# Another order of the steps of a period in the recurrence of a hybrid diffusion layer

## What was changed

Only the four lists of steps change; every step does what it did. OS stands behind X3 instead of X4. S1 stands ahead of cum, AV ahead of T3 and tr ahead of out; F1 is behind QMms, F2 ahead of Nt. On ScalarE AV comes ahead of tr and out. On VectorE ks comes ahead of F0, F1a before k0b instead of behind T2, S1 ahead of T2, kk ahead of T3, F2 ahead of Am. On GpSimd Fb comes ahead of TTp and kk.

```diff
--- before.py
+++ after.py
@@ -223,12 +223,12 @@
 SHIFT["bon"] = SHIFT["AV"] = 0
 SHIFT.update((f"{x}{l}", 0) for x in "XT" for l in range(LEVELS))
 
-ORDER_PE = ["ZU", "X0", "F1", "QMq", "T0", "QMms", "X1", "lora", "T1", "S0", "OL0", "X2", "cum", "S1", "T2", "OL1",
-            "X3", "AV", "out", "T3", "tr", "X4", "OS", "A", "T4", "Nt", "F2", "in"]
-ORDER_ACT = ["ZU", "X0", "X1", "tanh", "eW", "X2", "exps", "eT", "X3", "out", "tr", "AV", "X4", "F2"]
-ORDER_DVE = ["F0", "T0", "ks", "QM", "k0b", "bon", "T1", "S0", "b", "T2", "F1a", "S1", "til", "T3", "kk", "k0",
-             "F1b", "O", "kkb", "T4", "T0i", "Nt", "k0r", "Am", "in", "F2"]
-ORDER_POOL = ["bon", "F0", "TTp", "kk", "Fb", "Bb", "dP", "k0r"]
+ORDER_PE = ["ZU", "X0", "QMq", "T0", "QMms", "F1", "X1", "lora", "T1", "S0", "OL0", "X2", "S1", "cum", "T2", "OL1",
+            "X3", "OS", "AV", "T3", "tr", "out", "X4", "A", "T4", "F2", "Nt", "in"]
+ORDER_ACT = ["ZU", "X0", "X1", "tanh", "eW", "X2", "exps", "eT", "X3", "AV", "tr", "out", "X4", "F2"]
+ORDER_DVE = ["ks", "F0", "T0", "QM", "F1a", "k0b", "bon", "T1", "S0", "b", "S1", "T2", "til", "kk", "T3", "k0",
+            "F1b", "O", "kkb", "T4", "T0i", "Nt", "k0r", "F2", "Am", "in"]
+ORDER_POOL = ["bon", "F0", "Fb", "TTp", "kk", "Bb", "dP", "k0r"]
 
 
 def steps(order, u):
```

## The computation

```python
def wkv_scan(r, w, k, v, z, b, s0, reverse):      # 12 heads of 64
    def step(s, inp):
        r_t, w_t, k_t, v_t, z_t, b_t = inp
        sz = jnp.einsum('bhvk,bhk->bhv', s, z_t)
        s = s * w_t[:, :, None, :] + sz[..., None] * b_t[:, :, None, :] + v_t[..., None] * k_t[:, :, None, :]
        return s, jnp.einsum('bhvk,bhk->bhv', s, r_t)
    s_final, o = lax.scan(step, s0, xs, reverse=reverse)

kk = k_h * k_k;  kk = kk * lax.rsqrt(jnp.sum(kk * kk, axis=-1, keepdims=True) + L2_EPS)
o = o_f + o_b                                      # forward and backward scan
mu = jnp.mean(o, -1);  var = jnp.mean(jnp.square(o - mu), -1)
o = (o - mu) * lax.rsqrt(var + GN_EPS) * ln_g + ln_b + (bonus_f + bonus_b)
y_c = o * (jax.nn.sigmoid(xg) @ g_lora)
```

## Where the time went without the edit

| what | us |
| --- | --- |
| median of three runs | 2123.58 |
| the profiled execution, its span | 2125.8 |
| TensorE busy in the span | 2045.0 (96%) |
| VectorE busy | 1203.7 (57%) |
| ScalarE busy | 737.9 (35%) |
| GpSimd busy | 233.0 (11%) |
| level products of the recurrence, first and last start | 595.1 and 855.7 |

### Its profile

How to read it: one execution, slowest core, us unless ns; L and a number is a source line. 1 busy time by engine, 2 the same in 40 slices (tenths; PEclk the granted TensorE clock), 3 DMA queues, 4 the chain that set the end, 5 groups by cost and what they waited for, 6 DMA issues and landing times.

```text
span 2125.8 us, 41275 instructions
## 1 busy us (share of the span) xinstructions
PE 2045.0 (96%) x17678; PEld 1801.6 (85%) x17678; DVE 1203.7 (57%) x2074; ACT 737.9 (35%) x1298; POOL 233.0 (11%) x381
## 2 busy tenths in 40 slices
PE   5999999998889999998999999999999999999997
PEld 3579999876667878787999999999999998887886
DVE  2337648874758887544555555546546544445544
ACT  3232222222554554223423323323332333333333
POOL 1001000001235544100000000000000000000001
PEclk9999999999989999999999999999999999999999
DMA  9998767655010100743544444444444436434341
GB/s 364 362 346 297 270 236 279 236 212 164 2 34 8 31 4 15 269 146 105 173 163 149 154 149 149 161 141 149 168 134 150 157 120 242 134 124 133 119 139 60
DMA packets 206055, 342.85 MB, mean 161 GB/s; under 512 B 15997, under 2 KB 139699, under 8 KB 203760
## 3 DMA queue, kind: packets, MB, share of 16 engines
q1 hardware_dynamic: 194560, 301.59, 41.4%
q0 software_dynamic: 11312, 38.61, 4.9%
HBM read 332.62 MB, written 10.31 MB: 161 GB/s over the span
## 4 chain that ended last, share of the span: by engine, by line
PE 89%; DVE 4%; DMA 2%; ACT 2%; issue 2%; POOL 1%; SPq 0%; DVEq 0%; ACTq 0%; POOLq 0%
PE ps L889 25%; PE ps L891 25%; PE ps L890 25%; PE ps L928 2%; DMA ring<-in_w_mod_dram 2%; PE ps L1136 1%; PE ps L1144 1%; PE ps L1127 1%; PE ps L1261 1%; PE ps L1154 1%; PE ps L1225 0%; PE ps L1053 0%; PE ps L1067 0%; PE ps L1362 0%; PE ps L1228 0%
## 5 line engine op out<-in xcount | busy, mean ns | idle before, releaser
L1826 DVE TENSOR_TENSOR w_split<-ring,w_split 128x1024 fp32r<-128x1024 f32 (+1 forms) x392 | 476.7, 1219 | 538.3 <-ACT w_split L1478 536.8
L1478 ACT ACTIVATE w_split<-ring 128x1024 fp32r<-128x1024 f32 (+1 forms) x392 | 411.3, 1052 | 841.2 <-PE ps L891 764.1
L889 PE MATMUL ps<-h_split,w_split 128*128 128x384 f32 x1776 | 595.9, 336 | 0.4 <-DVE h_split L2281 0.4
L891 PE MATMUL ps<-h_split,w_split 128*128 128x384 f32 x1776 | 593.4, 334 | 0.0
L890 PE MATMUL ps<-h_split,w_split 128*128 128x384 f32 x1776 | 593.4, 334 | 0.0
L889 PEld LDWEIGHTS ps<-h_split,w_split 128*128 128x128 f32 x1776 | 333.3, 188 | 8.0 <-issue 8.0
L890 PEld LDWEIGHTS ps<-h_split,w_split 128*128 128x128 f32 x1776 | 333.4, 188 | 0.0
L891 PEld LDWEIGHTS ps<-h_split,w_split 128*128 128x128 f32 x1776 | 333.3, 188 | 0.0
L889 PE MATMUL ps<-w_split,h_split 128*128 128x512 f32 (+1 forms) x528 | 200.1, 379 | 0.1
L890 PE MATMUL ps<-w_split,h_split 128*128 128x512 f32 (+1 forms) x528 | 196.0, 371 | 0.0
L891 PE MATMUL ps<-w_split,h_split 128*128 128x512 f32 (+1 forms) x528 | 195.8, 371 | 0.0
(11 more groups left out here) (404 smaller groups left out, 2569.8 us busy)
## 6 DMA issues: line engine op xcount, KB each, us to landing
ring<-in_w_up_dram SPq DMA_DIRECT2D x88, 1024.0 KB, 4.9
ring<-in_w_in_dram SPq DMA_DIRECT2D x46, 1024.0 KB, 7.4
ring<-in_w_down_dram SPq DMA_DIRECT2D x44, 1024.0 KB, 5.5
ring<-in_w_mod_dram SPq DMA_DIRECT2D x64, 512.0 KB, 7.6
ring<-in_w_mod_dram SPq DMA_DIRECT2D x32, 1024.0 KB, 5.8
arena<-in_w_mod_dram POOLq DMA_DIRECT2D x32, 512.0 KB, 5.5
ring<-in_w_out_dram SPq DMA_DIRECT2D x16, 1024.0 KB, 5.5
consts<-in_w_mod_dram POOLq DMA_DIRECT2D x64, 256.0 KB, 4.5
```

The source lines that it names most:

```text
L889: mm(o_, lh, rh, start=start, stop=False)
L891: return mm(o_, ll, rh, start=False, stop=stop)
L1478: AC(wh[k % SPLITS][:, 0:width(n)], arrived(n), ACT.Copy).then_inc(s_hi, 1)
L1826: V.tensor_tensor(wl[k % SPLITS][:, 0:w], arrived(n), wh[k % SPLITS][:, 0:w].bitcast(F32), ALU.subtract).then_inc(s_lo, 1)
```

## Forecast, written ahead of the run

TensorE was taken to bound the recurrence, busy 230.28 of 240 us at full clock. Terms of -2 and +3, +1, -1 to +1 and nothing were summed to about +1 us on 2123.58: 2124.5 us, range 2117 to 2131 us.

## Measured

Change in run time: +0.21%.

The changed kernel took 2131.01 us (median of 22 runs, 2127.26 to 2134.1), the kernel before 2127.18 us (22 runs, 2120.98 to 2131.22; the 2123.58 us above was the median of the first three). The ratio is 1.0021, with a 95% interval of 1.0014 to 1.0028: slower by 3.0 to 6.0 us. The profiled execution's span was 2128.3 us against 2125.8 us.

What follows compares the result with a forecast made beforehand.

Steps and rivals of the forecast that it cites:

- The step of the prediction that failed: TensorE's list in the recurrence: moving S1 before cum was put at nothing, as TensorE's sum stays.
- The state outputs (OS) ahead of T3: TensorE, 18 periods: filling a gap of about 0.1 us, about -2 us; A products waiting some 0.15 us more, +3 us.
- Key squares: VectorE: three passes of about 0.42 us before its fourth update in two of three groups, 0.5 us each, +1 us.
- The final steps' other places: Half of the periods: final steps only change places with steps that have slack, -1 to +1 us.
- The way to the slower side that the prediction named: In-order VectorE: final steps and key squares delay updates, 2136 us; slower by over 0.5% had chance 0.04.

## Looking back

### Why the prediction was wrong

The forecast was 2124.5 us, about 1 us over the kernel before, and within half a per cent. It stayed within half a per cent, but the loss was 3.0 to 6.0 us, and the time, 2131.01 us, came out 0.01 us outside the range of 2117 to 2131 us. Below, "the 16 periods" are 16 turns of the recurrence's loop in the profiled executions, all at full clock. They took 231.32 us before and 234.33 us after.

The main cause of the slowdown is the swap of two steps on TensorE: S1, a product of the state chain, and cum, the sums of the decays that ScalarE's exponentials read. The step of the prediction that failed said of it: "The move of S1 before cum I put at nothing, as TensorE's sum stays." The sum stays, but cum is what releases ScalarE, and it had no slack: ScalarE stood 0.14 us before its exponentials in the kernel before too, and started 0.10 to 0.11 us after cum's semaphore update in both kernels. With S1, some 0.2 us, ahead of cum, ScalarE waits 0.36 us in each period, and behind the exponentials stands, in the same list, the copy that TensorE's step T3 needs (X3 and T3 are the first and the second products of the fourth level of the inverse). T3 starts 0.05 us after that copy's end. From the first product of X3 to the first of T3 it took 1.73 us in an ordinary period, for 1.50 us before. With this swap alone undone the changed kernel took 2127.38 us, a ratio of 1.0004 to the kernel before; with this swap alone made the kernel before took 2132.05 us, a ratio of 1.0021, the same as the whole change. The swap cost 4.2 us in the 16 periods of the former and 5.6 us in those of the latter. The Trainium skill says in "PSUM — Partial Sum Buffer", section "Engine vs sequencer instructions", that the queues of ScalarE, VectorE and GpSimd are strictly first in, first out; the runs agree: with the copy one place further ahead in ScalarE's list the stretch was 1.37 us.

The other terms:

- The state outputs (OS) ahead of T3, out of the place behind X4 (the fifth level's first products), were put at -2 and +3 us, together +1. The two terms were wrong, and that their sum was about right is luck. Moved alone in the kernel before, OS cost 0.7 us between X3 and T3 and nothing between X4 and A. In the place that it left, the wait for the copy of the transposes simply took OS's time: A, the products behind it, still came 0.90 us after X4. In the new place it fills a gap and makes no product earlier, as T3 waits for ScalarE's copy all the same; the 0.7 us come from three periods in which the gap was already filled by out, a step that stood ahead of T3 there. In the changed kernel five periods are different, those in which out or the key squares now make X4 late. There A follows X4 without a wait, after 0.62 us, and with OS put back after 0.88 us.
- Key squares (three passes of VectorE, once for each group of heads) ahead of VectorE's fourth update, +1 us, 0.5 us in each of two periods: from T3 to X4 these periods became 0.6 us longer, and the stretch from X4 to the next period gave 0.8 us back. That gain comes from OS having left it: with OS alone put back the stretch took 3.28 us for 2.43 us, and each of the two periods 15.80 us for about 15.0 us. With S1 behind cum again the two took 14.73 us each, 14.91 and 14.92 us in the kernel before.
- The final steps' other places, -1 to +1 us: the stretches from X0 to T0 (the first level's two products) and from T0 to X1 (the second level's first) exchanged 3.3 and 3.5 us, since F1, a final step, now stands in the other one. All of the change but the swap of S1 and cum is 1.2 us faster in the 16 periods (230.13 us for 231.32 us), and on top of the swap it is 2.6 us faster (234.33 us for 236.94 us). The whole time doesn't tell the former from zero.
- The way to the slower side that the prediction named, steps of VectorE that hold up its level updates, did not happen; the waits for them at the start of TensorE's level products (L1127) are 4.7 us in the whole recurrence, 4.4 us before.
- The middle of the range hung on the median of three runs of the kernel before, 2123.58 us. Over 22 runs it was 2127.18 us. With that one the same reasoning would have given about 2128 us. The terms as they stand, -2, +3, +1 and 0, also add up to +2 us and not to +1.

The 16 periods explain 3.0 us of the difference, and 0.9 us of these is a single stand of TensorE whose cause stays open (the last section). In these two traces the part ahead of them was 2.0 us shorter in the changed kernel, at another clock, and the part behind them 1.6 us longer, 1283.7 us for 1282.1 us. What made the latter, the runs don't show. The 4.5 us that the ratio gives for 2127 us has an interval that holds all of this.

### What to carry to other kernels

When two steps on the bounding engine change places, its sum says nothing. Ask of each of the two which other engine waits for it and how soon: here the swap of one that was needed at once with one that was needed later cost 0.2 us in every period. And ask, for the engine that is released, what else stands behind in its list, since all of it comes late. A short wait counts as a sign: 0.14 us before ScalarE's exponentials said that they started as soon as cum let them. Before work is moved out of a place, see in which periods it only covered a wait there: in those its going gains nothing, and the new place must be a gap too.

### What the runs showed of the hardware that was not expected

TensorE's granted clock in the early recurrence changes from run to run of nearly the same program. The two views of 15 us (busy times, granted clock, DMA share, GB/s), the kernel before and then the changed one:

```profile
595.00:610.00 15.00, 12.73 (x204) 9.34 (x204) 5.55 (x19) 7.57 (x19) 4.08 (x8) 0.50 0.01 3
```

```profile
595.00:610.00 15.00, 11.01 (x314) 8.57 (x306) 6.51 (x22) 10.28 (x25) 6.33 (x13) 0.92 0.09 28
```

The kernel before ran there at 0.50, the level of 1.2 GHz, the changed one at a mean of 0.92, most of the time at 2.4 GHz, and did 314 matmuls for 204. In four of the five other kernels the same stretch ran at 0.50 too, in the one with S1 put back at 0.57. In the 35 us ahead, in the kernel before and in the changed one, TensorE had been busy for 26.09 us at a mean of 0.93 and for 26.61 us at 0.99. The slower kernel had the better clock, so a comparison of whole spans (2128.3 and 2125.8 us) can understate the change. Only stretches at the same clock can be held against each other. What decided the clock here, the runs don't show.

Once in these periods TensorE also stood still within a step with nothing that the profile shows it to wait for, in the changed kernel inside T3:

```profile
737.95 0.42 PE L1144 MATMUL ps<-arena 64*64 64x32 f32 x12 [0.21 <-ACT arena L1621]
739.02 0.30 PE L1144 MATMUL ps<-arena 64*64 64x32 f32 x4 [0.65 <-issue]
```

In that period T3 to X4 took 2.24 us, where 1.30 us is ordinary. The kernel before shows no such stand in that place. With S1 put back behind cum the same stretch of the same period took 1.63 us, and with OS alone moved 1.71 us. With ScalarE's copy of X3 ahead of eT the stand came in the same step and was longer:

```profile
745.00 0.30 PE L1144 MATMUL ps<-arena 64*64 64x32 f32 x4 [0.95 <-issue]
```

Its cause stays open.
